# A decoder layer: opening the first projection by k tile, with loads in halves and products by term

### What does this kernel compute?

```python
def reference(x, positions, attn_pre_g, w_qkv, ...):      # x: 256 x 2048, f32
    h = rms_norm(x, attn_pre_g)
    qkv = h @ w_qkv                                       # 2048 x 6144
    ...                                                   # rotary, two kinds of attention, 16 heads
    x = x + rms_norm(mix @ w_o, attn_post_g)              # 2048 x 2048
    h = rms_norm(x, ffn_pre_g)
    y = (gelu(conv3(h @ w_gate)) * (h @ w_up)) @ w_down   # d_ff 8192
    return x + rms_norm(y, ffn_post_g)
```

### What was edited?

- x comes in five parts (two of 256 columns, three of 512), the first three weight units in halves of one k tile; the queue carries them in the order of their use. The identity goes in front of x on SyncE's queue, and the gain columns are first on ScalarE's.
- Each of the first six k tiles has its transposes in a bank of its own and its own semaphore steps. Only two k tiles are transposed before the first product. TensorE waits there for the identity and for x, and no longer for the gain columns; ScalarE and VectorE wait for those.
- In the first three units the products go by term: four with `w_hi*hT_hi`, then four with `w_lo*hT_hi`, then four with `w_hi*hT_lo`, each term behind its own wait. The transposes of the next two k tiles stand between a unit's halves.
- The warm-up has eight products instead of ten, and four more stand behind the first transposes.
- From unit 3 on, the casts of a unit are issued one unit ahead, not two; the squares of x begin at unit 3 instead of unit 1 and still end at unit 8.

The parts of the diff that matter (VectorE waits for the same two constants; line counts and the new semaphores are left out):

```diff
-        X_PARTS, WARM_UP = 4, 10
+        X_PARTS = ((0, 256), (256, 512), (512, 1024), (1024, 1536), (1536, 2048))
+        OPENING, WARM_UP = 3, 8
...
+        def opening_bank(b, kk):
+
+            return bank[(2, 3, 6, 7, 4, 5)[2 * b + kk]]
+
...
             def load_x(q):
-                cs = slice(q * (D // X_PARTS), (q + 1) * (D // X_PARTS))
+                cs = slice(*X_PARTS[q])
                 sp.dma_start(resid[:, :, cs], x_rows[:, :, cs]).then_inc(s_x[q], 16)
+
+            def load_half(n, kk):
+
+                sp.dma_start(stage[n][:, kk * CHUNK:(kk + 1) * CHUNK],
+                             qkv_rows[:, 2 * n + kk, 0:CHUNK]).then_inc((s_open_w[n], s_stage[n])[kk], 16)
...
-                        if isinstance(i, int) and i == 0 and n < X_PARTS:
-                            load_x(n)
+                        if isinstance(i, int) and i == 0 and n < OPENING:
+                            load_half(n, 0)
+                            load_half(n, 1)
+                            if n < 2:
+                                load_x(n + 1)
+                            continue
                         load(i * (QUAD_UNITS // RING) + n // RING, n % RING,
                              qkv_rows[:, 2 * kp:2 * kp + 2, bass.ds(col, CHUNK)], 2)
+                        if isinstance(i, int) and i == 0 and n in (3, 4):
+                            load_x(n)
...
+            sp.dma_start(ident[:, :], identity).then_inc(s_ident, 16)
+            load_x(0)
             load_quad(0)
...
-            act.dma_start(ident[:, :], identity).then_inc(s_boot, 16)
-            act.dma_start(cols[:, 0:KT], attn_pre_g).then_inc(s_boot, 16)
+            act.dma_start(cols[:, 0:KT], attn_pre_g).then_inc(s_cols, 16)
...
+            def opening_high_left(n):
+
+                act.wait_ge(s_open_w[n], 16)
+                nc.scalar.copy(w_hi[n][:, 0:CHUNK], stage[n][:, 0:CHUNK]).then_inc(s_open_hi, 1)
+
+            def opening_high_right(n):
+
+                act.wait_ge(s_stage[n], 16)
+                nc.scalar.copy(w_hi[n][:, CHUNK:UNIT], stage[n][:, CHUNK:UNIT]).then_inc(s_hi, 1)
+
+            def opening_row_high(k):
+
+                act.wait_ge(s_open_xT, k + 1)
+                kk = k % 2
+                nc.scalar.activation(hT_hi[:, k, :], opening_bank(k // 2, kk)[:, kk * SEQ:(kk + 1) * SEQ],
+                                     ACT.Copy, scale=cols[:, k:k + 1]).then_inc(s_hT_hi, 1)
...
             def quad(i):
                 for n in range(QUAD_UNITS):
                     if isinstance(i, int) and i == 0:
-                        if n < KT // 2:
-                            residual_high(n, 0, 0)
                         if n == 0:
-                            first_high_part()
-                        if n == 1:
-                            high_part(0, 1)
-                            high_part(0, 2)
-                        if 1 <= n < KT // 2:
+                            opening_row_high(0)
+                            opening_high_left(0)
+                            opening_row_high(1)
+                            opening_high_right(0)
+                        if 1 <= n < OPENING:
+                            opening_high_left(n)
+                            opening_row_high(2 * n)
+                            opening_high_right(n)
+                            opening_row_high(2 * n + 1)
+                        if OPENING <= n < KT // 2:
+                            residual_high(n, -OPENING, 0)
+                        if OPENING - 1 <= n < KT // 2:
+                            high_part((n + 1) // RING, (n + 1) % RING)
+                        if n == KT // 2 - 1:
                             high_part((n + 2) // RING, (n + 2) % RING)
                         if n > KT // 2 + 1:
                             high_part(n // RING, n % RING)
-                        if 1 <= n <= KT // 2:
-                            act.wait_ge(s_x[(n - 1) // 2], 16)
-                            residual_sumsq((n - 1) % 2, (n - 1) // 2)
+                        if OPENING <= n <= KT // 2:
+                            for q in ((0,), (1,), (2,), (3,), (4,), (5, 6, 7))[n - OPENING]:
+                                residual_sumsq(q % 2, q // 2)
...
+                        opening_row_low(0)
+                        opening_low_left(0)
+                        opening_row_low(1)
+                        opening_low_right(0)
+                    if first and 1 <= n < OPENING:
+                        opening_low_left(n)
+                        opening_row_low(2 * n)
+                        opening_low_right(n)
+                        opening_row_low(2 * n + 1)
+                    if first and OPENING <= n < KT // 2:
+                        residual_low(n, 0, 0)
+                    if first and OPENING - 1 <= n < KT // 2:
+                        low_part((n + 1) // RING, (n + 1) % RING)
+                    if first and n == KT // 2 - 1:
...
+            def opening_transposes(k):
+
+                kk = k % 2
+                for t in range(TT):
+                    ins = nc.tensor.transpose(
+                        opening_bank(k // 2, kk)[:, kk * SEQ + t * P:kk * SEQ + (t + 1) * P],
+                        resid[:, t, k * P:(k + 1) * P], ident[:, :])
+                ins.then_inc(s_open_xT, 1)
+
+            def opening_products(n, kk, a, b, start=False):
+
+                for j in range(CT):
+                    o = bank[Q_BANK + j // 2][:, (j % 2) * SEQ:(j % 2 + 1) * SEQ]
+                    w = slice(kk * CHUNK + j * P, kk * CHUNK + (j + 1) * P)
+                    ins = nc.tensor.matmul(o, a[n][:, w], b[:, 2 * n + kk, :], start=start and j % 2 == 0,
+                                           stop=False, skip_group_check=True)
+                return ins
+
+            def opening_half(n, kk):
+
+                pe.wait_ge(s_hT_hi, 2 * n + kk + 1)
+                pe.wait_ge((s_open_hi, s_hi)[kk], n + 1)
+                opening_products(n, kk, w_hi, hT_hi, n == 0 and kk == 0)
+                pe.wait_ge((s_open_lo, s_lo)[kk], n + 1)
+                opening_products(n, kk, w_lo, hT_hi)
+                pe.wait_ge(s_hT_lo, 2 * n + kk + 1)
+                return opening_products(n, kk, w_hi, hT_lo)
+
...
-            pe.wait_ge(s_boot, 16 * 2)
+            pe.wait_ge(s_ident, 16)
...
+                    if first and n < OPENING:
+                        opening_half(n, 0)
+                        if n < 2:
+                            pe.wait_ge(s_x[n + 1], 16)
+                            opening_transposes(2 * n + 2)
+                            opening_transposes(2 * n + 3)
+                        else:
+                            transpose_residual(OPENING, 0)
+                        opening_half(n, 1).then_inc(s_used, 1)
+                    if first and OPENING <= n < KT // 2:
...
-                    if first and n < 6:
+                    if first and OPENING - 1 <= n < KT // 2 - 2:
                         if n % 2 == 0:
-                            pe.wait_ge(s_x[n // 2 + 1], 16)
+                            pe.wait_ge(s_x[n // 2 + 2], 16)
                         transpose_residual(n + 2, 0)
...
             pe.wait_ge(s_x[0], 16)
-            for b in range(2):
-                transpose_residual(b, 0)
+            for k in range(2):
+                opening_transposes(k)
+            stay_warm(4)
             quad(0)
```

More of the change, by code:

```diff
@@ L205, in layer_kernel @@
         SSQ_COL = KEYS
+        def opening_bank(b, kk):
+            return bank[(2, 3, 6, 7, 4, 5)[2 * b + kk]]
         def rows_bank(b, kk):
             return bank[UP_BANKS[kk if b == 0 else (b + 1) % 4]]
[L212 to L215, removed]
+        s_x = [sem(f"x_loaded{q}") for q in range(len(X_PARTS))]
+        s_open_w = [sem(f"opening_weights_left_half{n}") for n in range(OPENING)]
+        s_open_hi = sem("opening_w_hi_left_half_ready")
+        s_open_lo = sem("opening_w_lo_left_half_ready")
+        s_ident = sem("identity_loaded")
+        s_cols = sem("attn_gain_columns_loaded")
+        s_open_xT = sem("opening_k_tiles_transposed")
         s_const = sem("consts_loaded")
@@ L456, in mix_high @@
                                oT[:, half * CT:(half + 1) * CT, :]).then_inc(s_mix_hi, 1)
-            act.wait_ge(s_boot, 16 * 2)
+            act.wait_ge(s_cols, 16)
             def quad(i):
@@ L561, in _ @@
                 if n < KT // 2:
-                    residual_high(n, KT // 2, KT)
+                    residual_high(n, KT // 2 - OPENING, KT)
                 if n == 1:
@@ L711, in low_part, with opening_low_left, opening_low_right, opening_row_low @@
                                         ALU.subtract).then_inc(s_lo, 1)
[L713 to L720, removed]
+            def opening_low_left(n):
+                dve.wait_ge(s_open_hi, n + 1)
+                nc.vector.tensor_tensor(w_lo[n][:, 0:CHUNK], stage[n][:, 0:CHUNK],
```

(43 more changed lines are left out.)

### What did one profiled run look like?

How to read it: one execution, slowest core, us unless ns; L and a number is a source line. 1 busy time by engine, 2 the same in 40 slices (tenths; PEclk the granted TensorE clock), 3 DMA queues, 4 the chain that set the end, 5 groups by cost and what they waited for, 6 DMA issues and landing times.

```text
span 1484.8 us, 24359 instructions
## 1 busy us (share of the span) xinstructions
PE 1469.3 (99%) x8274; PEld 1283.8 (86%) x8274; DVE 961.5 (65%) x1419; ACT 684.5 (46%) x933; POOL 203.3 (14%) x192
## 2 busy tenths in 40 slices
PE   8999999999999999999999999999999999999997
PEld 8999999978888888888888888888888888888886
DVE  6657576866576777666777666777667545445455
ACT  6444444444564444444444444444444444444443
POOL 0516162620000111000111000111000000000000
PEclk9999999999999999999999999999999999999999
DMA  7665565545556665666665666665665556555553
GB/s 246 205 187 159 176 191 172 165 146 178 176 182 202 186 189 168 193 198 197 185 188 168 195 198 197 185 186 169 195 198 195 194 191 194 192 193 194 191 192 130
DMA packets 126807, 276.31 MB, mean 186 GB/s; under 512 B 8976, under 2 KB 9776, under 8 KB 126512
## 3 DMA queue, kind: packets, MB, share of 16 engines
q1 hardware_dynamic: 125808, 274.65, 60.0%
q10 hardware_dynamic: 960, 1.16, 0.2%
HBM read 273.67 MB, written 2.10 MB: 186 GB/s over the span
## 4 chain that ended last, share of the span: by engine, by line
PE 97%; DVE 1%; DMA 1%; ACT 1%; issue 0%; SPq 0%; DVEq 0%; ACTq 0%
PE psum L1170 32%; PE psum L1366 23%; PE psum L1174 16%; PE psum L1151 4%; PE psum L1155 4%; PE psum L1153 4%; PE psum L1188 4%; PE psum L1192 4%; PE psum L1190 4%; DMA stage<-in_w_qkv 1%; PE psum L1233 0%; PE psum L1239 0%; PE psum L1119 0%; DVE y_out L1099 0%; PE psum L1217 0%
## 5 line engine op out<-in xcount | busy, mean ns | idle before, releaser
L710 DVE TENSOR_TENSOR w_lo<-stage,w_hi 128x1024 fp32r<-128x1024 f32 x511 | 631.7, 1240 | 451.2 <-ACT w_hi L402 446.4
L402 ACT CAST w_hi<-stage 128x1024 fp32r<-128x1024 f32 x511 | 535.3, 1050 | 602.1 <-PE psum L1174 254.9
L1170 PE MATMUL psum<-hT,w_hi 128*128 128x512 f32 x2048 | 643.9, 396 | 0.7 <-DVE hT L727 0.7
L1174 PEld LDWEIGHTS psum<-hT,w_lo 128*128 128x128 f32 x2048 | 384.7, 188 | 91.0
L1174 PE MATMUL psum<-hT,w_lo 128*128 128x256 f32 x2048 | 402.4, 278 | 0.0
L1170 PEld LDWEIGHTS psum<-hT,w_hi 128*128 128x128 f32 x2048 | 311.7, 189 | 1.0 <-DVE hT L727 0.9
L691 POOL TENSOR_TENSOR act_g<-act_g,rms_bc 128x256 f32<-128x256 f32 x64 | 76.4, 1194 | 616.9 <-ACT act_g L557 616.9
L1366 PE MATMUL psum<-w_hi,a_hi 128*128 128x512 f32 x512 | 159.0, 389 | 0.0
L1366 PE MATMUL psum<-w_lo,a_hi 128*128 128x512 f32 x512 | 158.9, 389 | 0.0
L1366 PE MATMUL psum<-w_hi,a_lo 128*128 128x512 f32 x512 | 158.9, 389 | 0.0
L1151 PE MATMUL psum<-hT,w_hi 128*128 128x256 f32 x512 | 149.5, 292 | 1.9 <-DVE w_lo L716 1.6
(11 more groups left out here) (122 smaller groups left out, 1153.6 us busy)
## 6 DMA issues: line engine op xcount, KB each, us to landing
stage<-in_w_gate SPq DMA_DIRECT2D x128, 512.0 KB, 3.8
stage<-in_w_up SPq DMA_DIRECT2D x128, 512.0 KB, 3.7
stage<-in_w_down SPq DMA_DIRECT2D x128, 512.0 KB, 4.7
stage<-in_w_qkv SPq DMA_DIRECT2D x96, 512.0 KB, 3.7
stage<-in_w_o SPq DMA_DIRECT2D x32, 512.0 KB, 3.9
resid<-in_x SPq DMA_DIRECT2D x4, 512.0 KB, 7.8
post_g<-in_attn_post_g SPq DMA_DIRECT2D x1, 1024.0 KB, 6.2
ffn_g<-in_ffn_post_g SPq DMA_DIRECT2D x1, 1024.0 KB, 6.4
```

What stands on the lines that cost most here:

```text
L402: nc.scalar.copy(w_hi[s][:, :], stage[s][:, :]).then_inc(s_hi, 1)
L710: nc.vector.tensor_tensor(w_lo[s][:, :], stage[s][:, :], w_hi[s][:, :].bitcast(F32), ALU.subtract).then_inc(s_lo, 1)
L1170: nc.tensor.matmul(bank[banks[j]][:, :], w_hi[s][:, w], hT[:, k, :, :], start=(k == 0), stop=False, skip_group_check=True)
L1174: ins = nc.tensor.matmul(bank[banks[j]][:, SEQ:2 * SEQ], w_lo[s][:, w], hT_hi[:, k, :], start=False, stop=(k == KT - 1), skip_group_check= ...
```

### How fast was the old version?

| | before |
|---|---|
| median of 3 executions | 1485.14 us (1484.89 to 1486.67) |
| profiled execution, its own time | 1486.63 us |
| its span in the profile | 1484.8 us |
| TensorE matmul busy | 1469.3 us, 99% of the span |
| VectorE, ScalarE busy | 961.5 us (65%), 684.5 us (46%) |
| chain that ended last, by engine | PE 97%, DVE 1%, DMA 1%, ACT 1% |
| HBM read and written | 273.67 MB and 2.10 MB, 186 GB/s |

### What did the forecast say?

The prediction took TensorE, 99% busy behind the opening, to bound the kernel. Its terms, -2.3 - 0.5 - 0.3 + 0.1 = -3.0 us, gave 1482.1 us, range 1480.3 to 1484.0.

### Faster or slower?

The kernel needs nearly the same time, 0.29% less.

| | before | after |
|---|---|---|
| median of 11 executions each | 1485.19 us | 1481.29 us |
| lowest to highest | 1484.89 to 1486.70 | 1480.11 to 1482.96 |
| profiled execution, its own time | 1486.63 us | 1480.68 us |
| its span | 1484.8 us | 1478.9 us |

The medians are 3.9 us apart (0.26%), and 1481.29 us lies in the predicted range (1480.3 to 1484.0). Over all executions the ratio is 0.9971, 95% interval 0.9963 to 0.9978, that is 0.29% faster. The executions of each kernel fall into groups: before, six took 1484.89 to 1485.19 us and five 1486.56 to 1486.70; after, five took 1480.11 to 1480.74, one 1481.29 and five 1481.88 to 1482.96. A median can jump from one group to the other.

The account below looks back on a forecast made before the run.

Parts of the forecast that it names:

- the weight supply stays ahead of TensorE: New waits inside the halves: the DMA supply, at 387 GB/s, was claimed to stay ahead of TensorE.
- Whatever the opening saves should reach the end nearly whole.: Opening, where TensorE waits for first operands: since TensorE is busy in 99% of the span behind it, savings reach the end.
- the wait of 0.37 us before unit 2: TensorE's wait at 18.99 us: claimed to mostly go, minus 0.3 us.
- The earlier start: Opening: transposes near 5.5 us, ScalarE free near 6.3, first product near 7.5 instead of 9.8 us, minus 2.3 us.
- The clock: Opening products at half clock up to 14.2 us: some 16 instead of 21 would run slow, minus 0.5 us.
- what was given back: New waits inside the halves, for casts and low parts between terms: claimed to cost 0.1 us or so.
- -4.5 us in case the clock never fell: Opening: the total change claimed if TensorE's clock never falls, -4.5 us instead of -3.0 us.

### Why the predicted time was right and its main reason was not

**The main cause.** Before, unit 2 (the third unit of q's weights) could not start before 19.0 us, however early or fast the products ahead of it were: call this a floor. The floor came from the order of work on ScalarE and VectorE. ScalarE cast a unit that was two ahead, and squared a part of x, in front of the rows that TensorE needed next. The new order took that away, and only then did the earlier start and the full clock reach the end. Two comparisons at the first attention wait (314.48 us before, 310.06 after, 4.42 us apart) show it:

- With the clock held at full by extra warm-up products, the kernel before reached it at 314.51 us, and at 312.06 with the new order of casts and squares in addition: 2.45 us from the order. The other 2.0 us, from 312.06 to 310.06, come with the earlier start of the changed kernel.
- With the old order put back into the changed kernel, and everything else kept (constants, halves, products by term, warm-up), it came at 313.76 us: 3.70 of the 4.42 us went. By estimate 1.4 of these are the half clock that followed TensorE's longer wait (2.79 us), and 2.3 the order itself.

In device time, the old order put back took the ratio to the kernel before from 0.9971 to 0.9995 (0.9985 to 1.0004), with executions from 1482.39 to 1487.48 us.

Casts and squares, on ScalarE and on VectorE, moved together in all these runs; how much is due to each is not separated. Of the chain before, the wait for unit 3's load (1.67 us of idle ScalarE until 15.63) belongs to the cast, with the cast's own 1.05 us, and 0.72 us to the square. VectorE too formed unit 3's low part, from 16.72 us, ahead of its part of rows 4 and 5 at 18.06.

**How the kernel before was held.** The page before puts only 1% of the chain on DMA. Over the first 20 us the chain tells more: the load of unit 3 lands at 15.6 us, ScalarE casts it, squares x at 16.59, makes rows 4 and 5 (the k tiles of the transposed x that unit 2 needs) from 17.2, VectorE completes their low part by 18.95, and TensorE starts unit 2 at 18.99. TensorE itself did not need unit 3 until unit 2 was done. The forecast had said that the weight supply stays ahead of TensorE. It did, but not ahead of ScalarE, which waited 1.65 us for unit 2 and 1.67 us for unit 3. The Trainium skill, "TensorE: Matmul & The Clock Gate", "Architectural detail: the array is 16× 32×32, not 1× 128×128", says that ScalarE and VectorE take their instructions strictly first in, first out. The trace agrees: rows 4 and 5, whose transposes were done by 15.3 us (0.60 us from 14.71), ran from 17.21 on, behind the cast that waited for its load.

**"Whatever the opening saves should reach the end nearly whole."** This step failed for the kernel before. It was argued from TensorE being 99% busy, and the wait of 0.37 us before unit 2 entered only as a gain of 0.3. That wait was short because the half clock and the late start had filled the time up to the floor. With the constants alone changed (the identity first on SyncE's queue, TensorE no longer waiting for the gain columns), the first product started 0.74 us earlier, the wait grew to 2.03 us, and unit 2 started at 19.42; the median was 1487.11 against 1485.21 us. With TensorE kept busy by warm-up products so that the clock stayed at full, the first product started at 10.13, the wait grew to 2.04 us and unit 2 started at 19.02, 0.03 us from where it was. The two largest terms of the sum, start and clock, were each worth nothing in the kernel before.

**Other parts of the change move the floor too.** With the old order in the changed kernel, unit 2 started at 16.30 us, 2.7 us before the floor of 18.99. About 1.4 us of it is unit 3's load, which ScalarE could cast at 14.22 instead of 15.63; x's later parts stood behind it in the queue. The rest is the order of products by term: TensorE started 0.51 us after ScalarE began rows 4 and 5, without their low part, where it had been 1.78 us (17.21 to 18.99). Neither was changed alone, so this split is read from the traces and not shown by a run.

**The earlier start: -2.3 us forecast.** The first product came at 6.72 instead of 9.79 us, 3.07 us earlier: the transposes began at 4.91, not at the estimated 5.5, and ScalarE's first row at 5.60, not 6.3, as the gain columns took 2.0 us to land instead of 5.5. Of that, loads in halves are worth 1.39 us (8.11 us with whole units and quarters of x), and 1.16 us of them reached the first attention wait. The Trainium skill, "Perfetto Trace Analysis", "DMA Optimizations", says that splitting DMAs into smaller chunks may allow some to start sooner; here the gain is of that kind, since the bytes are the same and the first ones are used sooner.

**The clock: -0.5 us forecast.** The granted clock never fell in the opening of the profiled execution (1.00 from 7 to 14 us, before 0.53), so the term was 1.9 us (4.4 us of products 0.21 us apart that would run 0.12 us apart), not 0.5. The four warm-up products added behind the first transposes were not the reason: without them TensorE idled 1.01 us before its first product, the clock stayed at 1.00, and the median was 1480.48 us.

**The sum.** Terms as they stand in the changed kernel: start -3.07, clock -1.9, the wait at unit 2 -0.37, which is -5.3; 4.42 remained. Of the 0.9 us given back, 0.44 are the transposes of two k tiles that moved from ahead of the first product to behind it, and the rest are small gaps in the opening (0.20 us at 17.48 among them). The forecast of -3.0 was short on start and clock and counted 0.1 for what was given back. It had named -4.5 us in case the clock never fell, close to the 4.42; that is in part luck, as its start was 0.8 us too small and what is given back 0.8 us too small. The prediction named the product at the floor and the wait before it, but not that a shorter way up to it lengthens the wait.

**The measured 3.9 against 4.4 us.** The medians, 1485.19 and 1481.29 us, are 3.9 us apart, the means, 1485.79 and 1481.33, 4.5 us, and the lowest times 4.8 us. The executions before lie in two groups 1.6 us apart, and the median before is the highest of the lower group, while the median after lies between two groups. In the profiled execution before, the clock fell behind the first attention wait, which cost 1.6 us (94.83 against 93.25 us from that wait to the next transposes), so this fall probably makes the groups; in the changed kernel no trace shows it.

### What carries over to other kernels?

A short wait on the busiest engine can hide a floor, a time before which its next work cannot start whatever is saved ahead of it: before adding up savings ahead of it, follow the chain back from that wait, and see whether it runs through the work to be shortened or, as here, through another engine's queue and a load that is needed only later. In a queue that runs in order, work for a unit two ahead belongs behind the work that the next unit needs, above all while its load is still on the way. Where a floor and a late start hide each other, neither shows its worth alone: added warm-up products gave 0, the order of casts and squares 1.05 us, both together 2.42 us at the first attention wait, in one profiled execution each. An early start is also worth less than it seems if what comes first in the queue pushes back the load on the floor's path: with the identity put ahead of the weights, the cast of unit 3 and unit 2's first product both came 0.43 us later.

### What did the runs show of the hardware?

- Waits of nearly the same length were followed by half clock in one kernel and not in another. Behind a TensorE wait of 2.03 us until 19.42 the clock was 0.50 from 20 to 23 us; behind one of 2.04 us until 19.02 it stayed at 1.00. Behind the attention's wait of 1.85 us it fell in seven of the nine profiled executions, and not in those of the changed kernel with and without its four added warm-up products.
- Two openings with nearly the same work on TensorE did not see the same clock. With the order of casts and squares alone changed, TensorE's work up to the first product was as before (transposes at 6.88 against 6.81 us, first product at 9.86 against 9.79), but the clock was low from 11 to 14.5 us, not from 7.5 to 14.2. The Trainium skill, "TensorE: Matmul & The Clock Gate", "Part 1: The HAM clock gate (the "warmup" mystery)", says that the number of slow matmuls of one kernel varies from run to run. The traces here agree as far as they go: some 21 slow products in one and 14 in the other, in two kernels with one trace each.
